# The expert router's last head: masks multiplied and summed on VectorE instead of Pool

**Profiler page.** One profiled execution on the slowest core, in us unless ns is written; L12 is line 12 of the kernel. 1 busy time (PEld: TensorE's weight loads), 2 busy tenths in 40 slices (PEclk: granted clock), 3 DMA queues, 4 the chain that ended last, 5 costly groups with the idle time before them and its releaser, 6 DMA issues.

```text
span 3413.5 us, 50006 instructions
## 1 busy us (share of the span) xinstructions
PE 3138.4 (92%) x15686; PEld 2591.4 (76%) x15686; DVE 2918.8 (86%) x5420; ACT 1056.8 (31%) x1587; POOL 1952.5 (57%) x1465
## 2 busy tenths in 40 slices
PE   7898999399999999999998796399999999999997
PEld 4455555378999999999997363378999999999996
DVE  2654278897999999999998588887999999999998
ACT  2132111243333333333333211143333333333332
POOL 0000035685777787777774034785777777777663
PEclk9999999699999999999999897699999999999999
DMA  4131253159999999999997010159999999999995
GB/s 204 50 124 53 84 212 148 43 246 362 407 409 409 403 405 386 406 405 398 401 398 282 25 50 0 74 234 386 409 408 410 400 404 388 409 406 407 403 404 201
DMA packets 244779, 994.44 MB, mean 291 GB/s; under 512 B 22624, under 2 KB 72544, under 8 KB 205152
## 3 DMA queue, kind: packets, MB, share of 16 engines
q0 software_dynamic: 147456, 536.94, 39.8%
q1 hardware_dynamic: 97248, 456.52, 33.8%
HBM read 940.15 MB, written 53.22 MB: 291 GB/s over the span
## 4 chain that ended last, share of the span: by engine, by line
PE 82%; DVE 10%; DMA 3%; issue 3%; POOL 1%; ACT 1%; DVEq 0%; SPq 0%; POOLq 0%; ACTq 0%
PE bankA L1200 10%; PE bankA L1202 10%; PE bankA L1201 10%; PE bankA L1287 7%; PE bankD L1188 7%; PE bankD L1213 6%; PE bankD L1214 6%; PE bankD L1212 6%; PE bankA L1214 3%; PE bankA L1213 3%; PE bankA L1212 3%; PE bankD L1333 2%; DMA hT<-in_u,idxc 2%; PE bankA L1279 1%; PE bankD L1324 1%
## 5 line engine op out<-in xcount | busy, mean ns | idle before, releaser
L1200 PE MATMUL bankA<-hh,uh 128*128 128x384 f32 x2048 | 688.8, 336 | 12.2 <-DVE ul L1037 12.2
L1202 PE MATMUL bankA<-hh,ul 128*128 128x384 f32 x2048 | 688.8, 336 | 0.0
L1201 PE MATMUL bankA<-hl,uh 128*128 128x384 f32 x2048 | 687.4, 336 | 0.0
L522 POOL DMA_INDIRECT hT<-in_v,idxc x320 | 463.2, 1448 | 177.2 <-issue 68.6
L522 POOL DMA_INDIRECT hT<-in_u,idxc x320 | 449.9, 1406 | 174.5 <-issue 71.9
L499 POOL TENSOR_TENSOR mask<-mask,topf 128x1280 f32<-128x1280 f32 x32 | 92.0, 2895 | 760.2 <-DVE mask L974 760.2
L627 ACT ACTIVATE wt<-bankA 128x384 f32<-128x384 f32 x256 | 125.9, 492 | 963.2 <-PE bankA L1202 963.2
L1053 DVE SCALAR_TENSOR_TENSOR acc<-hT,a,acc 128x1024 f32<-128x1024 f32 x320 | 399.2, 1277 | 12.3 <-DMA hT<-in_v,idxc 12.0
L1200 PEld LDWEIGHTS bankA<-hh,uh 128*128 128x128 f32 x2048 | 385.8, 188 | 23.1 <-issue 13.3
L1213 PE MATMUL bankD<-vl,wh 128*128 128x512 f32 x1024 | 399.8, 390 | 0.0
L1044 DVE CUSTOM_DVE_ANT_0 hT<-hT,htok 128x1024 f32<-128x1024 f32 x320 | 382.9, 1220 | 19.7 <-DMA hT<-in_u,idxc 18.2
(11 more groups left out here) (188 smaller groups left out, 5493.6 us busy)
## 6 DMA issues: line engine op xcount, KB each, us to landing
uraw<-in_uT SPq DMA_DIRECT2D x128, 1024.0 KB, 10.6
vraw<-in_vP SPq DMA_DIRECT2D x128, 1024.0 KB, 7.9
gp<-gates_scratch SPq DMA_DIRECT2D x64, 768.0 KB, 16.4
gates_scratch<-gbuf SPq DMA_DIRECT2D x10, 4096.0 KB, 11.6
sq<-in_ada SPq DMA_DIRECT2D x14, 2048.0 KB, 7.9
wch<-in_ada SPq DMA_DIRECT2D x10, 2048.0 KB, 8.0
wch<-in_wq SPq DMA_DIRECT2D x8, 2048.0 KB, 8.0
gates_scratch<-gbuf SPq DMA_DIRECT2D x2, 3840.0 KB, 18.0
```

Source lines behind the costliest of these rows:

```text
L522: pool.indirect_dma_start(out=row_buf[slot], out_offset=None, in_=table.rearrange("l e d -> (l e) d"), in_offset=bass.IndirectOffsetOnAxis ...
L1200: pe.matmul(abank[c], hi, hh[:, k, :], start=k == 0, stop=False)
L1201: pe.matmul(abank[c], hi, hl[:, k, :], start=False, stop=False)
L1202: last = pe.matmul(abank[c], lo, hh[:, k, :], start=False, stop=k == K - 1)
```

**Starting point.**

| what | value |
|---|---|
| time, median of 3 runs (lowest, highest) | 3412.12 us (3411.96, 3420.07) |
| the profiled execution's own time | 3415.33 us |
| span of its profile | 3413.5 us |
| TensorE (PE) busy | 3138.4 us, 92% |
| VectorE (DVE) busy | 2918.8 us, 86% |
| Pool busy | 1952.5 us, 57% |
| ScalarE (ACT) busy | 1056.8 us, 31% |
| mean granted TensorE clock | 0.961 |

**Computes.**

```python
def peer(h, wq, keys, u, v):
    x = h.reshape(-1, d)
    q = (x @ wq).reshape(t, PEER_HEADS, 2, PEER_HALF)
    sc = jnp.einsum('thpc,hpnc->thpn', q, keys)
    s_top, i_top = lax.top_k(sc, PEER_TOPK)
    cand = (s_top[:, :, 0, :, None] + s_top[:, :, 1, None, :]).reshape(t, PEER_HEADS, PEER_TOPK * PEER_TOPK)
    cs, ci = lax.top_k(cand, PEER_TOPK)
    i1 = jnp.take_along_axis(i_top[:, :, 0], ci // PEER_TOPK, axis=-1)
    i2 = jnp.take_along_axis(i_top[:, :, 1], ci % PEER_TOPK, axis=-1)
    idx = i1 * PEER_N_KEYS + i2
    g = jax.nn.softmax(cs, axis=-1)
    ...   # per token: gelu(u[idx] . x) * g, then the weighted sum of v[idx]
```

**Patch.** VectorE's loop covers heads 1 to 6, and head 7 follows as its own copy of the code. Behind the first two steps of the gates' softmax, VectorE multiplies both masks of head 7 and sums them with one reduction each into `i12`; then it goes on with the softmax. Pool's head 7 (two multiplies, three folds, two small adds) is gone, so that its counters of folds advance seven times per layer. Everything else is as before.

```diff
                     pool.tensor_tensor(m3[:, :, 0:8], m3[:, :, 0:8], m3[:, :, 8:16], ALU.add).then_inc(mask_folded, 1)
-                    pool.wait_ge(mask_folded, h * 2 + (L * PH * 2 + 1))
+                    pool.wait_ge(mask_folded, h * 2 + (L * (PH - 1) * 2 + 1))
...
-                    pool.wait_ge(mask_folded, h * 2 + (L * PH * 2 + 2))
+                    pool.wait_ge(mask_folded, h * 2 + (L * (PH - 1) * 2 + 2))
...
-                    pool.wait_ge(mask_halved, h + (L * PH + 1))
+                    pool.wait_ge(mask_halved, h + (L * (PH - 1) + 1))
...
                 pool.tensor_tensor(hl[:, :, :], hT[:, :, 0:TD], hh[:, :, :].bitcast(F32), ALU.subtract
                                    ).then_inc(h_split, 1)
-                pick_keys(PH - 1)
...
                 head(0, first=True)
-                with v.Fori(1, PH) as h:
+                with v.Fori(1, PH - 1) as h:
                     head(h)
+                head(PH - 1, final=True)
                 steps[0] += per_head * PH
...
                 then(v.tensor_copy(gsum[:, :], g3[:, :, 0]))
                 v.tensor_tensor(g3, g3, gsum[:, :].unsqueeze(2).to_broadcast([P, TILES * PH, TOPK]), ALU.subtract
                                 ).then_inc(gexp_in, 1)
+                for c in range(2):
+                    last = v.tensor_tensor(mask[:, c, :, :, :], mask[:, c, :, :, :],
+                                           topf[:, c, :, :].unsqueeze(2).to_broadcast([P, TILES, TOPK, TOPK]), ALU.mult)
+                last.then_inc(mask_scaled, 1)
+                v.wait_ge(mask_scaled, (L + 1) * PH)
+                for c in range(2):
+                    last = v.tensor_reduce(i12[:, :, c, (PH - 1) * TOPK:PH * TOPK], mask[:, c, :, :, :], AX.X, ALU.add)
+                last.then_inc(mask_done, 1)
                 v.wait_ge(gexp_out, L + 1)
                 then(v.tensor_reduce(gsum[:, :], g3, AX.X, ALU.add))
```

More of the change, by code:

```diff
@@ L506, in pick_keys @@
                     pool.tensor_tensor(m3[:, :, 0:8], m3[:, :, 0:8], m3[:, :, 8:16], ALU.add).then_inc(mask_folded, 1)
-                    pool.wait_ge(mask_folded, h * 2 + (L * PH * 2 + 1))
+                    pool.wait_ge(mask_folded, h * 2 + (L * (PH - 1) * 2 + 1))
                     pool.sem_inc(pool_passed, 1)
                     pool.tensor_tensor(m3[:, :, 0:4], m3[:, :, 0:4], m3[:, :, 4:8], ALU.add).then_inc(mask_folded, 1)
-                    pool.wait_ge(mask_folded, h * 2 + (L * PH * 2 + 2))
+                    pool.wait_ge(mask_folded, h * 2 + (L * (PH - 1) * 2 + 2))
                     pool.sem_inc(pool_passed, 1)
                     pool.tensor_tensor(m3[:, :, 0:2], m3[:, :, 0:2], m3[:, :, 2:4], ALU.add).then_inc(mask_halved, 1)
-                    pool.wait_ge(mask_halved, h + (L * PH + 1))
+                    pool.wait_ge(mask_halved, h + (L * (PH - 1) + 1))
                     pool.sem_inc(pool_passed, 1)
                     for c in range(2):
-                        last = pool.tensor_tensor(i12[:, :, c, slice(h * TOPK, (h + 1) * TOPK) if isinstance(h, int) else bass.ds(h * TOPK, TOPK)],
+                        last = pool.tensor_tensor(i12[:, :, c, bass.ds(h * TOPK, TOPK)],
                                                   mask[:, c, :, :, 0], mask[:, c, :, :, 1], ALU.add)
@@ L900, in routing, with head @@
                     v.wait_ge(out_done, 32)
-                def head(h, first=False):
+                def head(h, first=False, final=False):
                     done = [0]
@@ L963, in head @@
                     then_h(v.tensor_scalar(pick[:, 0, :], ci, 4, None, ALU.logical_shift_right))
-                    v.tensor_copy(gt[:, :, 0:TOPK] if first else gt[:, :, bass.ds(h * TOPK, TOPK)], csv[:, :, :])
+                    v.tensor_copy(gt[:, :, h * TOPK:(h + 1) * TOPK] if first or final else gt[:, :, bass.ds(h * TOPK, TOPK)],
+                                  csv[:, :, :])
                     then_h(v.tensor_tensor(pick[:, 1, :], low4[:, :], pick[:, 0, :], ALU.logical_shift_right))
```

**Effect.** The edit hardly moved the run time (-0.15%).

| | before | after |
|---|---|---|
| time, median of 14 runs each, beside each other | 3418.22 us | 3411.56 us |
| ratio after/before, 95% interval | | 0.9985 [0.9978, 0.9992] |
| the same two kernels once more (20 and 10 runs) | 3416.83 us | 3409.16 us, 0.9979 [0.9969, 0.9988] |
| tail of layer 1 (end of the last mask to TensorE's first transpose) | 13.13 us | 9.00 us |
| tail of layer 2 | 13.13 us | 9.00 us |

The change makes the kernel faster: 0.15% of 3418 us is 5.1 us (2.7 to 7.5), and in the second comparison 0.21%, 7.2 us (4.1 to 10.6). The two tails became 2 x 4.13 = 8.3 us shorter. That is outside the first interval and inside the second.

What follows compares the result with a forecast made beforehand. TensorE's wait in the router's tail, ended by Pool, was taken as the path: 0.15 + 0.85 + 6.0 + 0.8 + 0.3 + 0.85 + 0.5 = 9.5 us, saving 3.4 per layer, about 7 in all. Forecast 3405 us, between 3399 and 3412.

Steps and rivals of the forecast that it cites:

- the starting time: Whole kernel before the change: 3412.12 us, median of three runs, from which about 7 us were taken to reach 3405 us.
- The main cause: Router's tail, each layer: Pool's seven operations set the end of TensorE's 13.1 us wait; VectorE's four save 3.4 us.
- Everything behind the tail starts earlier and keeps its length: Gate matrices, then experts: they start earlier by the tail's saving, 3.4 us per layer, and keep their length.
- The steps of the gates shrink once Pool is idle: VectorE's gate softmax in the tail: copy 2.81 to 0.15 us, subtraction 3.43 to 0.85, last multiply 1.31 to 0.85.
- the new tail: Each layer from 640.8 us: seven terms sum to 9.5 us, so TensorE starts near 650.2 instead of 653.6.
- The multiplies and sums: VectorE's four mask operations per tail: about 1.45 us each, 5.8 in all, plus 0.2 for a semaphore wait: 6.0.
- the 0.5 us for small waits: VectorE in each layer's tail: some 0.5 us of small waits, counted in the 9.5 us sum.
- The way to the other side: Loop exit: bringing in head 7's copy stalls over 9 us per layer, about 3425 us; slower by over 0.3%: 0.07.

**Why the prediction was right in its mechanism and wrong in its number.**

What was forecast: TensorE waits idle for the router's last head, Pool's chain of seven operations sets the end of that wait, VectorE does the same in less time, and the kernel becomes 7 us faster than the 3412.12 us of its three runs (3405 us), with a chance of 0.76 that the change stays within 0.3%.

- **The step that failed** is the starting time that the 7 us were taken from, which set 3405 us. It was the median of three runs, 3412.12 us, of which the highest was 3420.07. Over 14 runs the kernel before had a median of 3418.22 us, and over 20 others 3416.83. Against 3418.22 a time of 3405 us means a gain of 13.2 us; measured were 5.1 us (2.7 to 7.5) and, in the second comparison, 7.2, and the two tails in the traces give 8.3. The changed kernel came out at 3411.56 us, at the upper end of the range of 3399 to 3412.
- **The main cause** is as forecast. TensorE waits in each layer from the last mask to the first transpose. With Pool's two multiplies, three folds and two small adds that stretch took 13.13 us; with VectorE's two multiplies and two sums, gate work included, 9.00 us. That is 4.13 us per layer and 8.3 us for both. The kernel became 5.1 us faster in one comparison (2.7 to 7.5) and 7.2 us in another (4.1 to 10.6). Both gains are clear of zero, although under 0.3%.
- **Everything behind the tail starts earlier and keeps its length.** This held. A tail made 17.2 us longer than before in each layer cost 35.5 us; with the masks left out and the tail 8.95 us shorter, 17.8 us were gained. By these two the experts' stage gives nothing back. A single trace of the changed kernel had suggested otherwise, with 4.9 us lost to late rows in one half of the experts; a second trace of the same kernel didn't lose them. It stays open why the first comparison lies below the 8.3 us of the tails; the second holds them within its interval.
- **The steps of the gates shrink once Pool is idle.** This held and carries much of the gain. The 40-element copy went from 2.81 to 0.19 us, the subtraction over 640 elements from 3.43 to 0.82, the last multiply from 1.31 to 0.82. When Pool was made to do another subtraction of 6.70 us in the same place, VectorE's subtraction took 7.16 us, the tail 15.3 us, and the kernel 3.8 us more than before the change. Held up for so long, the changed kernel had nothing left of its gain.
- **A term of the sum was mis-sized** too, the new tail: the sum had 9.5 us from the copy on, and it took 8.85 (642.44 to 651.29). The multiplies and sums took 5.7 us instead of 6.0, the 0.5 us for small waits were hardly there, and only the reciprocal (0.40 instead of 0.3) and the copy (0.19 instead of 0.15) were longer. The reciprocal's 0.40 stood in the trace of the kernel before. In addition, the idle time between the last mask and the copy fell from 0.30 to 0.15 us. The forecast was therefore 3.4 us per layer where 4.1 were found. That the medians differ by 6.7 us, nearly the 7 that were forecast, is luck in part: the tails give 8.3, and the first comparison lies below them.
- **The way to the other side**, a stall on the separate copy of head 7's code, didn't come. With that copy alone the stretch from one head's mask to the next took 30.14 us against 30.23, and the time was 0.9996 of before [0.9987, 1.0005]. With the masks on VectorE and head 7 still in the loop, the kernel had the tail of 9.15 us and a ratio of 0.9983: the split of the loop is worth 0.15 us per layer in the traces and nothing that can be measured in the time.

The Trainium skill, "SBUF — State Buffer", section "Who interferes with whom", says that a VectorE instruction with two SBUF inputs contends with a Pool instruction that reads SBUF, as a copy in a two-port mode does, that whoever issues first blocks the other for the whole instruction, and that a `tensor_reduce` on this chip doesn't contend. The traces here agree: 7.16 us against 0.82 for the subtraction, and 0.82 us with Pool busy against 0.81 with Pool idle for the sum. A copy that began 0.04 us ahead of Pool's multiply took 0.19 us, and one that began 0.11 us behind it 2.81.

**What to carry to other kernels.**

Moving the last piece of a helper engine's work onto the engine that waits for it can pay twice when the two hold each other up: price the steps of the waiting engine without the helper (here 3.43 us became 0.82), not as the old profile shows them. Look for the last turn of a pipelined loop, where the helper has nothing left to overlap with: the seven other heads stayed on Pool, where the chain of head 6 ends some 14 us before the next masks are written. With an effect of 0.2%, add up the one stretch that changed in the trace, and test by a much longer and a shorter stretch whether it reaches the end, rather than compare two whole spans, which here differed by 6 us between two executions of the same kernel.

**What the runs showed of the hardware beyond that.**

- Which operations of VectorE are held by Pool depends on their kind. In the kernel before, with Pool in its chain, the sum (0.82 us) and the reciprocal (0.40) took the same as with Pool idle (0.81, 0.40), while the copy right behind the last mask took 2.81 us and the two-input operations ended about 0.7 us after Pool's (3.43 and 1.31 us instead of 0.82).
- Who starts first matters at the level of 0.1 us. With the mask work left on Pool, a copy that began at 640.79, behind Pool's multiply, took 2.81 us; in the variant with head 7 apart it began at 640.65, ahead of it, and took 0.19. That kernel's tail was nevertheless 0.24 us longer: Pool's two multiplies took 6.32 us there instead of 5.71, which outweighs one fold that took 1.52 instead of 1.88.
- Pool is held too. In the kernel before, two of its folds took longest in the tail, where each began before a held operation of VectorE had ended (646.57 against 647.07, and 649.97 against 650.47): 3.22 us against a median of 2.87 over all heads, and 1.88 against 1.53. The rows give lowest, median and highest of 16, in ns:

```profile
L506 POOL TENSOR_TENSOR mask<-mask x16: 2856/2873/3222, 463.7 to 2173.6; 128x1280 f32<-128x1280 f32 x16
L509 POOL TENSOR_TENSOR mask<-mask x16: 1517/1525/1881, 466.8 to 2177.0; 128x640 f32<-128x640 f32 x16
```

So about 0.7 us of each 13.13 us tail was Pool's own work drawn out, which the durations of VectorE alone don't show.
